# A hybrid conformer and RG-LRU trunk with routed experts: a fixed second expert turn, and the gated recurrence in two pairs of heads

## The diff under test

Turn 1 becomes fixed as well: it takes the first 32 tokens of experts 4 to 7 (`FIRST` is now 8), with a flag from the counts that leaves out an expert without tokens; its weights no longer wait for the table and aren't copied between lanes. What these experts hold above 32 tokens goes to later turns. The first three phases of turn 0 sit in slots 2, 0 and 1 of the ring, so the places of its loads, and the order in which they are issued, are turned as well. In the recurrence, heads 0 and 1 go through all steps before heads 2 and 3; the product of gate and input moves from GpSimd to VectorE; the gates have eight PSUM banks, not four; and the VectorE rows of parts 11 and 12 of the modulation are split into pieces between the other work.

```diff
-MAXP = 16
+MAXP = 17
...
-FIRST = NSUB
+FIRST = 2 * NSUB
...
+        def slot(i, ph):
+
+            return (ph + RING - 1) % RING if isinstance(i, int) and i == 0 and ph < RING else ph % RING
+
         def piece(l, i, ph, at):
 
             if isinstance(i, int) and i == 0 and RING <= ph < RING + ASIDE[l]:
                 return aside[ph - RING][:, bass.ds(at, PIECE)]
-            return wbuf[:, bass.ds(at + ph % RING * NSUB * PIECE, PIECE)]
+            return wbuf[:, bass.ds(at + slot(i, ph) * NSUB * PIECE, PIECE)]
+
+        def fixed_turn(i):
+            return isinstance(i, int) and i < 2
...
             guess_aside(0, 3, (0, 1, 2))
             ada_load(4)
             sp.wait_ge(ada_used, 2 * 3 + 2)
-            guess(0, 0)
+            guess(0, 1)
             ada_load(5)
             ada_load(6)
             sp.wait_ge(o_mm, DC // 2)
-            guess(0, 2)
+            guess(0, 0)
...
                 for ph in range(RING + ASIDE[l], PHASES):
-                    sp.wait_ge(m.used[ph - RING], 1)
+                    sp.wait_ge(m.used[(ph + 1) % RING], 1)
                     guess(l, ph)
...
-                passes = sp.value_load(tab[0:1, 0:1], min_val=MINP, max_val=MAXP)
-
-                now = entries(0, 1, NE - 1), entries(5, 1, 1)
+
+                sp.wait_ge(m.tables, 1)
+                flags = [sp.value_load(has[0:1, j:j + 1], min_val=0, max_val=1) for j in range(NSUB)]
                 for ph in range(PHASES):
                     if ph < RING:
-                        sp.wait_ge(m.used[ph if ph < ASIDE[l] else ph + RING], 1)
+                        sp.wait_ge(m.used[(1, 2, 5)[ph]], 1)
                     else:
                         sp.wait_ge(m.used[ph - RING], 2)
-                    into(ph, now)
+                    for j in range(NSUB):
+                        sp.dma_start(ring(ph, j), experts_src(l)[ph // 2][(NSUB + j) * P:(NSUB + j + 1) * P,
+                                                                         (ph % 2) * PIECE:(ph % 2 + 1) * PIECE],
+                                     cond=(flags[j] > 0)).then_inc(m.landed[ph], 16)
                     if (l, ph) == (0, RING - 1):
                         ada_load(7)
+                sp.wait_ge(route_ready, l + 1)
+                passes = sp.value_load(tab[0:1, 0:1], min_val=MINP, max_val=MAXP)
...
             sp.wait_ge(ux_mm, DC // 2)
-            guess(1, 1)
-            sp.wait_ge(ada_used, 2 * 11 + 2)
-            guess(1, 0)
+            guess(1, 2)
             sp.wait_ge(gate_mm, HEADS)
             guess_aside(1, 3, (0, 1))
+            sp.wait_ge(ada_used, 2 * 11 + 2)
+            guess(1, 1)
+            ada_load(13)
+            sp.wait_ge(o_mm, DC)
+            guess(1, 0)
             sp.wait_ge(cols_mm, 12)
             guess_aside(1, 3, (2,))
...
-            for h in range(HEADS):
-                two = slice(2 * h, 2 * h + 2)
-                pool.wait_ge(rg_ready, 4 * (h + 1))
-                g.tensor_tensor(vflat[:, two, :], vflat[:, two, :], C[:, two, :], ALU.mult).then_inc(iu_ready, 1)
...
                     for ph in range(4):
-                        if not first and not (second and ph == 0):
+                        if not fixed_turn(i):
                             repeat(ph)
...
                     if first:
-                        act.wait_ge(route_ready, l + 1)
-                        own = own_place(1)
-                        copy_lane(1, 0, own)
                         for b in range(4):
                             act.wait_ge(m.gath, 6 + b)
                             sorted_tokens(1, b)
-                        return own
-
-                own = turn(0)
+
+                turn(0)
+                turn(1)
+                act.wait_ge(route_ready, l + 1)
...
-            ada_back(10)
-
-            def decay(h):
-
-                act.wait_ge(nk_ready, 1)
-                act.wait_ge(rg_ready, 4 * h + 4)
-                for n in (2 * h, 2 * h + 1):
-                    a.activation(H[:, n, :], Dd[:, n, :], ACT.Tanh, scale=small[:, 2, n:n + 1]).then_inc(ta_ready, 1)
-                    act.wait_ge(ta_ready, 2 * n + 1)
+            for pair in range(2):
+                heads = (2 * pair, 2 * pair + 1)
+                for h in heads:
+                    two = (2 * h, 2 * h + 1)
+                    act.wait_ge(gate_mm, h + 1)
+                    for j, n in enumerate(two):
+                        a.activation(Dd[:, n, :], ps[:, 2 * h, j * T:(j + 1) * T], ACT.Sigmoid,
+                                     bias=pcol(PAR_B["ba"] + n)).then_inc(rg_ready, 1)
+                    act.wait_ge(nk_ready, 1)
+                    act.wait_ge(rg_ready, 2 * h + 2)
+                    for n in two:
+                        a.activation(H[:, n, :], Dd[:, n, :], ACT.Tanh, scale=small[:, 2, n:n + 1]).then_inc(ta_ready, 1)
+                act.wait_ge(u_ready, DC)
+                for h in heads:
+                    for j in range(2):
+                        n = 2 * h + j
+                        a.activation(vflat[:, n, :], ps[:, 2 * h + 1, j * T:(j + 1) * T], ACT.Sigmoid,
+                                     bias=pcol(PAR_B["bi"] + n)).then_inc(ig_ready, 1)
+                act.wait_ge(ta_ready, 8 * pair + 4)
+                for n in range(4 * pair, 4 * pair + 4):
                     a.activation(Dd[:, n, :], Dd[:, n, :], ACT.Exp, scale=small[:, 2, n:n + 1]).then_inc(ta_ready, 1)
-
-            for h in range(HEADS):
-                act.wait_ge(gate_mm, h + 1)
-                act.wait_ge(u_ready, DC)
-                for j in range(2):
-                    n = 2 * h + j
-                    a.activation(Dd[:, n, :], ps[:, 2 * (h % 2), j * T:(j + 1) * T], ACT.Sigmoid,
-                                 bias=pcol(PAR_B["ba"] + n)).then_inc(rg_ready, 1)
-                    a.activation(vflat[:, n, :], ps[:, 2 * (h % 2) + 1, j * T:(j + 1) * T], ACT.Sigmoid,
-                                 bias=pcol(PAR_B["bi"] + n)).then_inc(rg_ready, 1)
-                if h == 1:
-
-                    decay(0)
-                    decay(1)
-            decay(2)
-            decay(3)
+                for h in heads:
+                    act.wait_ge(b2_ready, h + 1)
+                    a.activation(H[:, 2 * h:2 * h + 2, :], H[:, 2 * h:2 * h + 2, :], ACT.Sqrt, scale=-1.0).then_inc(b_ready, 1)
+                if pair == 0:
+                    ada_back(10, 3)
+            norm_squares(3)
             ada_back(11)
-            for h in range(HEADS):
-                act.wait_ge(b2_ready, h + 1)
-                a.activation(H[:, 2 * h:2 * h + 2, :], H[:, 2 * h:2 * h + 2, :], ACT.Sqrt, scale=-1.0).then_inc(b_ready, 1)
-            norm_squares(3)
             ada_back(12)
...
+                v.tensor_scalar(has[0:1, :], count[0:1, NSUB:2 * NSUB], 1.0, None, ALU.is_ge).then_inc(m.tables, 1)
...
                     if first:
                         dve.wait_ge(m.used[5], 1)
                         v.tensor_copy(dn[:, 512:1024], ps[:, 7, :]).then_inc(m.dnd, 1)
-                        own = own_places(1)
-                        copy_lanes(1, 0, own)
-                        copy_lanes(1, 1, own)
...
+            rows11, rows12 = ada_steps(11), ada_steps(12)
+            take(rows11, 3)
             dve.wait_ge(y_ready, DC // 2)
-            for h in range(HEADS):
-                two = slice(2 * h, 2 * h + 2)
-                t = H[:, two, :]
-                dve.wait_ge(ta_ready, 4 * h + 4)
-                link(v.tensor_tensor(sg[:, :, :], Dd[:, two, :], Dd[:, two, :], ALU.mult))
-                v.scalar_tensor_tensor(out=t, in0=sg[:, :, :], scalar=1.0, in1=t, op0=ALU.add,
-                                       op1=ALU.mult).then_inc(b2_ready, 1)
-                dve.wait_ge(b2_ready, h + 1)
-            for h in range(HEADS):
-                two = slice(2 * h, 2 * h + 2)
-                t = H[:, two, :]
-                dve.wait_ge(b_ready, h + 1)
-                dve.wait_ge(iu_ready, h + 1)
-                link(v.tensor_tensor(t, t, vflat[:, two, :], ALU.mult))
-                states = [link.post(v.tensor_tensor_scan(vflat[:, n, :], Dd[:, n, :], H[:, n, :], 0.0, ALU.mult, ALU.add))
-                          for n in (2 * h, 2 * h + 1)]
-                for n in (2 * h, 2 * h + 1):
-                    dve.wait_ge(dve_link, states[n % 2])
-                    v.tensor_tensor(B[:, n, :], B[:, n, :], vflat[:, n, :], ALU.mult).then_inc(hs_ready, 1)
+            for pair in range(2):
+                heads = (2 * pair, 2 * pair + 1)
+                for h in heads:
+                    two = slice(2 * h, 2 * h + 2)
+                    dve.wait_ge(ta_ready, 8 * pair + 6 + 2 * (h % 2))
+                    link(v.tensor_tensor(sg[:, :, :], Dd[:, two, :], Dd[:, two, :], ALU.mult))
+                    v.scalar_tensor_tensor(out=H[:, two, :], in0=sg[:, :, :], scalar=1.0, in1=H[:, two, :], op0=ALU.add,
+                                           op1=ALU.mult).then_inc(b2_ready, 1)
```

(116 more changed lines are left out.)

8 lines of the change are left out of this document (1 added, 7 removed).

## The program it belongs to

```python
# layer 1, the recurrence
y  = gelu(h @ wy + by)
u  = causal_depthwise_conv(h @ wx + bx, cw, cb)          # 4 taps
r  = sigmoid(per_head(u, wa) + ba)
ig = sigmoid(per_head(u, wi) + bi)
log_a = -8 * r * softplus(-lam)
a, mult = exp(log_a), sqrt(-expm1(2 * log_a))
_, hs = associative_scan(lin_combine, (a, mult * ig * u), axis=1)
out = (hs * y) @ wo + bo

# both layers, the experts: top 1 of 4 groups, top 2 of its 8 experts
for each token and each of its 2 experts e, with gate weight g:
    hid = silu(x @ w_gate[e]) * (x @ w_up[e])            # 1024 -> 512
    y[token] += g * (hid @ w_down[e])                    # 512 -> 1024
```

## The kernel as it stood

| what | value |
|---|---|
| median of 3 runs | 1305.42 us |
| the profiled execution, its own time | 1307.04 us |
| its span in the trace | 1305.3 us |
| PE busy | 997.9 us (76%) |
| DVE busy | 613.1 us (47%) |
| ACT busy | 363.7 us (28%) |
| granted TensorE clock, mean | 0.867 |
| moved by DMA | 473.12 MB, mean 362 GB/s |
| chain that ended last | DMA 38%, PE 36%, DVE 14%, SPq 5% |
| matmuls of gate and up, L1667 | x2368, 350.1 us |
| matmuls of down, L1707 | x1152, 145.0 us |
| DVE product of gate and up, L1306 | x19 |

### Its profile

The page is one execution under the profiler, slowest core; times in us unless marked ns, Lnnn a source line. Parts: engine busy times, 40 slices in busy tenths (PEclk is TensorE's granted clock), DMA queues, the critical chain, the costliest instruction groups (busy, mean ns, idle before and its releaser), DMA issues.

```text
span 1305.3 us, 17729 instructions
## 1 busy us (share of the span) xinstructions
PE 997.9 (76%) x6356; PEld 549.1 (42%) x6356; DVE 613.1 (47%) x1035; ACT 363.7 (28%) x405; POOL 59.4 (5%) x85
## 2 busy tenths in 40 slices
PE   6999899667767766786779978988575666757766
PEld 4786786523312221231237867844231212213324
DVE  2684767344434423444442697563243334244443
ACT  2203322313222212332223251323232222223232
POOL 0000200000000000000000650020000000000000
PEclk8899979978877877878989998898798878878989
DMA  9949966998997999989999987667989999999992
GB/s 349 304 171 379 363 258 243 422 417 337 422 422 306 396 422 420 396 331 404 422 417 398 409 323 300 258 271 325 423 327 420 422 403 422 422 422 422 422 422 87
DMA packets 88437, 473.12 MB, mean 362 GB/s; under 512 B 11560, under 2 KB 22344, under 8 KB 41544
## 3 DMA queue, kind: packets, MB, share of 16 engines
q1 hardware_dynamic: 87800, 472.29, 89.6%
q10 hardware_dynamic: 592, 0.23, 0.1%
HBM read 565.82 MB, written 1.05 MB: 434 GB/s over the span
## 4 chain that ended last, share of the span: by engine, by line
DMA 38%; PE 36%; DVE 14%; SPq 5%; issue 3%; ACT 2%; DVEq 1%; ACTq 0%
DMA wbuf<-in_moe_w_up 15%; DMA wbuf<-in_moe_w_down 15%; PE ps L1667 11%; PE ps L1707 7%; PE ps L1486 4%; DVE wbuf L1283 3%; DVE wbuf L1286 3%; DMA wbuf<-in_moe_w_gate 3%; SPq L433 3%; PE ps L1499 2%; DMA adabuf<-in_ada_w 2%; PE ps L1647 2%; SPq L471 2%; DMA wbuf<-in_ada_w 1%; DVE side L865 1%
## 5 line engine op out<-in xcount | busy, mean ns | idle before, releaser
L1667 PE MATMUL ps<-wbuf,rowsum 128*32 128x512 f32 x2368 | 350.1, 751 | 208.1 <-DVE wbuf L1286 192.0
L703 ACT ACTIVATE wbuf<-wbuf 128x2048 f32 x102 | 194.7, 1912 | 456.6 <-DMA wbuf<-in_moe_w_up 215.9
L1667 PEld LDWEIGHTS ps<-wbuf,rowsum 128*32 128x32 f32 x2368 | 95.0, 152 | 459.0 <-DVE wbuf L1286 224.7
L1283 DVE COPY wbuf<-wbuf 128x2048 f32 x102 | 125.1, 1226 | 342.6 <-DMA wbuf<-in_moe_w_up 182.3
L1707 PE MATMUL ps<-wbuf,V 128*32 128x512 f32 x1152 | 145.0, 652 | 44.2 <-DVE wbuf L1286 44.2
L1286 DVE COPY wbuf<-wbuf 128x2048 f32 x102 | 125.2, 1227 | 15.0 <-DVE wbuf L1283 9.8
L1707 PEld LDWEIGHTS ps<-wbuf,V 128*32 128x32 f32 x1152 | 37.1, 118 | 141.4 <-issue 85.4
L1647 PE MATMUL ps<-sg,V 128*128 128x256 f32 x304 | 73.4, 385 | 2.7 <-DVE V L1328 2.7
L1647 PEld LDWEIGHTS ps<-sg,V 128*128 128x128 f32 x304 | 55.2, 191 | 25.7 <-issue 15.0
L1486 PE MATMUL ps<-side,wbuf 128*128 128x256 f32 x256 | 57.4, 388 | 0.8 <-ACT side L621 0.8
L1486 PEld LDWEIGHTS ps<-side,wbuf 128*128 128x128 f32 x256 | 49.9, 195 | 8.1 <-issue 1.0
(11 more groups left out here) (344 smaller groups left out, 1007.4 us busy)
## 6 DMA issues: line engine op xcount, KB each, us to landing
wbuf<-in_moe_w_gate SPq DMA_DIRECT2D x152, 1024.0 KB
wbuf<-in_moe_w_up SPq DMA_DIRECT2D x144, 1024.0 KB
wbuf<-in_moe_w_down SPq DMA_DIRECT2D x144, 1024.0 KB
adabuf<-in_ada_w SPq DMA_DIRECT2D x18, 2048.0 KB, 13.2
wbuf<-in_ada_w SPq DMA_DIRECT2D x3, 4096.0 KB, 19.0
wbuf<-in_cm_w SPq DMA_DIRECT2D x8, 1024.0 KB, 12.5
side<-in_moe_w_up SPq DMA_DIRECT2D x8, 1024.0 KB, 8.6
adabuf<-in_moe_w_down SPq DMA_DIRECT2D x8, 1024.0 KB, 9.5
```

What stands on the lines that cost most here:

```text
L703: a.activation(piece(l, i, ph, PIECE), piece(l, i, ph, own), ACT.Copy).then_inc(m.lane1, 1)
L1283: v.tensor_copy(piece(l, i, ph, 2 * PIECE), piece(l, i, ph, own[0])).then_inc(m.lane23, 1)
L1667: last = mm(ps[SLOTS * j:SLOTS * (j + 1), bank, :], xg[:, SLOTS * j:SLOTS * (j + 1), 4 * h + k], piece(l, i, ph, j * PIECE)[:, k * F:(k + ...
```

## A guess before measuring

The DMA queue was taken to bound most expert turns, the TensorE and VectorE chain the start of each expert stage. Gains of 7 + 6 + 1 = 14 us, with none or one expert loaded twice, gave 1294 us, range 1280 to 1319.

## On the chip

New time over old: 1.0141, so slower.

| | before | after |
|---|---|---|
| median | 1305.24 us (1304.46 to 1310.38) | 1322.69 us (1321.54 to 1326.13) |
| ratio, 95% interval | 1 | 1.0141 [1.0109, 1.0173] |
| span of the profiled execution | 1305.3 us | 1320.1 us |
| moved by DMA | 473.12 MB | 473.11 MB |
| turns, layer 0 + layer 1 | 10 + 9 | 10 + 10 |

The account below looks back on a forecast made before the run.

Parts of the forecast that it names:

- the number of turns: Expert turns per layer: one turn more in a layer appears only in the slower case, with a time near 1322 us.
- 14 us of gains: Whole kernel: 7 us from layer 0's loads, 6 from the recurrence, 1 from layer 1's copies.
- the likeliest case: Both layers: none or one of experts 4 to 7 loaded twice, 14 us saved, 1294 us; faster had chance 0.55.
- strongest way to the other side: Two or three experts loaded twice, 30 to 45 us, or one turn more; near 1322 us; slower had chance 0.25.
- No expert loaded twice: Experts 4 to 7 above 32 tokens load twice, up to 14.9 us each; none or one expected over both layers.
- The load stream of layer 0, 7 us: Layer 0's expert start: nearly idle queue fills, stream moves up 7 us; TensorE's turn 1 can start about 4 us earlier.
- The recurrence, 6 us: Layer 1's recurrence: output projection starts near 777 us, second half waits for last scan near 795; whole ends 6 us earlier.
- The turns of layer 1 apart from the further one, 1 us: Layer 1's expert turns: queue stalls for a full ring, earlier start worth little; about 1 us from the copies.

## Afterwards

### Why the prediction was wrong

**The main cause.** The change made the kernel slower by 1.4% (1322.69 against 1305.24 us, ratio 1.0141) because layer 1 needs 10 turns and not 9. Its tokens make 36 blocks, up to 32 tokens of one expert each, which filled 9 turns of four places exactly; the fixed second turn keeps one place for expert 5, which has no token in this layer, so 37 places are asked for. With the groups of experts in layer 1 taken in another order, so that no fixed place is empty, the changed kernel took 1295.28 us, a ratio of 0.9918 to the kernel before: by the ratios the further turn costs 0.0223 of 1305 us, 29 us (27.4 by the medians). One empty turn put at the end of layer 1 of the kernel before cost 29 us too (1333.67 us, ratio 1.0224). With the fixed turn alone, and the recurrence as before, the kernel took 1329.15 us, 25.2 us more than before: the whole loss lies in the fixed turn.

**The step that failed: the number of turns.** The prediction added up 14 us of gains and set beside them only experts whose weights would be loaded twice; the likeliest case took 19 turns as given, and with it that time goes by bytes. The runs showed 20 turns, 473.1 MB as before, and 29 us for the turn. One turn more in a layer did stand in the prediction, as part of its strongest way to the other side, with a time near 1322 us, which is what came. But no price was worked out for the turn: the working beside that time was 30 to 45 us of further loads against 14 us saved, and no further loads came. That it met the measured time is luck.

Both parts of the step could have been found. No row of the trace shows which experts are empty, but the reference's own routing does, and the places can be counted from it. The price comes from a floor. A load takes 14.9 us, so a turn with three loads takes some 45 us and is bound by the queue; a turn with two would take 30 and meets a floor of 33 to 35 us from matmuls and copies that run for empty places too (35.46 us for a turn with nothing to load, of which 2.23 are spent behind the last load of the turn before).

**No expert loaded twice: right.** The prediction expected none or one among experts 4 to 7; none has more than 12 tokens in either layer, and both kernels move 473.1 MB.

**The load stream of layer 0, 7 us: right where it was looked at, too large for the layer.** The queue, nearly idle before at 210 to 220 us (93 GB/s), moves 288 GB/s there after the change. From the product of gate and up of turn 0 to that of turn 1 the time fell from 60.3 to 53.2 us, and about as much in every kernel with the fixed turn; TensorE starts turn 1 at 258.88 and not at 262.06 us, 3.2 us earlier where some 4 were foretold. But part came back. Up to the issue of `wy`, the first weights of layer 1, the three traces with the fixed turn need 656.1, 659.3 and 662.3 us, the three without 666.3, 661.0 and 661.1. The means are 659.2 and 662.8, some 3.6 us apart, no more than kernels with the same code differ. By the same means, 1.6 us were given back before the first product and 2.2 us behind turn 1; why wasn't traced, and neither is clear of that noise.

**The recurrence, 6 us: right in size, not in its account.** With this part of the change alone the kernel took 1298.35 us, 6.7 less than before by the ratio (3 to 10). The prediction had the output projection start near 777 us, 10.7 earlier than before; counted from the issue of `wy`, it starts 11.1 us earlier. It then let the second half of the projection wait for the last scan, near 795 us as before. In the changed kernel the last scans' products start at 781.68 us, and the second half of the projection follows the first at 783.37 us with no wait. The last X chunk is updated 9.8 us earlier (799.16 against 819.13 us, less the 10.2 us that were ahead at `wy`). Then some of it is given back. The columns of modulation parts 11 and 12 now follow the projection on TensorE, which has 11.0 us from the first of them to the router's matmuls (801.12 to 812.15 us) where it had 5.8 (821.09 to 826.85); part of that is the clock. From 801 to 812 us 0.69 of full speed was granted on average, so the lower of the two levels (1.2 GHz) for part of it, after TensorE had been busy through the projection; sixteen of these matmuls took 1.84 us first and sixteen of the same shape 3.55 us right behind. Before, 1.00 (2.4 GHz) was granted from 821 to 827 us. With both halves of the change in, the stretch from `wy` to turn 0 of layer 1 got 4.1 us shorter (5.0 with the groups in the other order), and 7.2 with the recurrence alone.

**The turns of layer 1 apart from the further one, 1 us: right.** With the groups in the other order and so with 9 turns, turn 1 comes 3.8 us earlier behind turn 0 (51.5 us against 55.3), but the turns after it take 343.2 us against 340.0: over all turns 394.7 against 395.3 us, 0.6 less. The queue moves 421 GB/s or more in most of them, as the prediction had it, and an earlier start is worth little there.

So without the further turn the change is worth 10.7 us by the ratio (1295.28 us) where 14 were foretold: 6.7 us of it come from the recurrence, as its run alone says, and 4.0 us are left for the fixed turn in both layers, where 8 were foretold. The 10.7 and the 6.7 us each have an error of 3 to 4 us, so the 4.0 us are not clear of noise. The kernel before wasn't run with the other order of groups, so what the order itself does to its time isn't known.

### What to carry to other kernels

A schedule in places of fixed size has a step in it: count the places before and after on the real data, down to the last one, and ask what an empty place does to the number of passes. Here one wasted place in a layer that was full to the last cost 29 us, nearly three times the 10.7 us that the change won without it. When bytes stay the same, look for the floor of a pass (here 33 to 35 us of matmuls and copies beside 14.9 us per load): loads spread over more passes can leave the queue idle even where it was the limit before.

### What the runs showed of the hardware

Two products of VectorE in the recurrence took 1.64 and 1.63 us before, and 0.69 us each after, for the same shape. The timelines of the kernel before, VectorE and then GpSimd:

```profile
777.37 1.64 DVE L1379 TENSOR_TENSOR sg<-trio 128x512 f32<-128x512 f32 x1
779.05 1.63 DVE L1380 SCALAR_TENSOR_TENSOR side<-sg,side 128x512 f32<-128x512 f32 x1
780.72 0.69 DVE L1379 TENSOR_TENSOR sg<-trio 128x512 f32<-128x512 f32 x1
```

```profile
776.76 3.37 POOL L562 TENSOR_TENSOR V<-V,trio 128x512 f32<-128x512 f32 x2 [5.79 <-ACT V L791]
```

The two slow ones start while a product of GpSimd runs (at 776.8 and 778.4 us, 1.7 us each), and the first one behind them takes 0.69. In the changed kernel, where these products of GpSimd are VectorE's own, all take 0.69 us, and two moved products take 1.29 us together:

```profile
759.90 0.69 DVE L1385 TENSOR_TENSOR sg<-trio 128x512 f32<-128x512 f32 x1 [0.65 <-ACT trio L798]
760.63 0.69 DVE L1386 SCALAR_TENSOR_TENSOR side<-sg,side 128x512 f32<-128x512 f32 x1
...
762.80 1.29 DVE L1393 TENSOR_TENSOR V<-V,trio 128x512 f32<-128x512 f32 x2
```

VectorE thus lost 1.9 us beside these two products of GpSimd, for work that costs it 1.29. It was the same beside the other two, which GpSimd ran from 767.39 us for 3.58 us: two row instructions of VectorE that started at 767.7 and 769.9 us took 2.17 us, where others of their shape took 1.29. The Trainium skill, SBUF — State Buffer, section "SBUF: two separate sides", says that a VectorE instruction with two SBUF inputs and a GpSimd instruction that reads SBUF compete for one pair of ports, that the first to start holds it for its whole instruction, and that the other blocks. The trace agrees: when each slow one started, GpSimd's product had some 1.1 us left, and with 0.69 us of its own that makes 1.8, near the 1.64 measured (an estimate, since times on GpSimd are rough).

In layer 1's turns with a DMA share of 1.01 the queue moved 417 to 422 GB/s from HBM, over windows of 43 to 64 us, on one core. The Trainium skill, DMA: Bandwidth & Descriptors, section "Where 436 GB/s comes from", gives about 435 GB/s for the fabric and about 358 GB/s as one core's limit at the HBM, and says that the HBM side binds for HBM to SBUF; it also calls a measured 425 GB/s near the fabric's rate. The measurement decides: 422 GB/s is near the fabric's figure, and 358 GB/s did not bind here.
